# Expert stage of a routed decoder layer: four weight slots, two slots each of gathered rows and of results, two banks of upward products

**Profiler page.** One profiled execution on the slowest core, in us unless ns is written; L12 is line 12 of the kernel. 1 busy time (PEld: TensorE's weight loads), 2 busy tenths in 40 slices (PEclk: granted clock), 3 DMA queues, 4 the chain that ended last, 5 costly groups with the idle time before them and its releaser, 6 DMA issues.

```text
span 1321.1 us, 18600 instructions
## 1 busy us (share of the span) xinstructions
PE 1194.2 (90%) x7009; PEld 953.3 (72%) x7009; DVE 819.8 (62%) x1479; ACT 570.8 (43%) x908; POOL 155.3 (12%) x166
## 2 busy tenths in 40 slices
PE   4789999999997999999999989997599989999966
PEld 1777677677675788999999988884477766666732
DVE  0856566666566445443443555457599988888937
ACT  1733323433334224333333441112288877777832
POOL 1210000000000000000000001110122244433101
PEclk9899999999999999999999989998699999999977
DMA  9542222422222033334335543155599999999764
GB/s 350 222 162 99 86 89 84 147 92 90 83 91 83 27 137 105 127 111 143 112 127 192 191 156 117 65 187 195 183 352 366 371 356 357 360 351 364 278 241 164
DMA packets 59663, 244.78 MB, mean 185 GB/s; under 512 B 8488, under 2 KB 17776, under 8 KB 49098
## 3 DMA queue, kind: packets, MB, share of 16 engines
q1 hardware_dynamic: 51186, 222.42, 46.6%
q0 software_dynamic: 7488, 18.29, 4.2%
q10 hardware_dynamic: 928, 3.28, 0.7%
HBM read 227.07 MB, written 24.72 MB: 191 GB/s over the span
## 4 chain that ended last, share of the span: by engine, by line
PE 70%; DMA 11%; DVE 10%; issue 4%; ACT 3%; SPq 1%; POOL 0%; POOLq 0%; DVEq 0%; ACTq 0%
PE p L1763 13%; PE p L2003 10%; PE p L2121 9%; DMA G<-in_we 8%; PE p L2013 5%; PE psS L2040 4%; PE p L1939 4%; PE psS L2003 3%; PE psS L2140 3%; PE p L2040 3%; PE psS L2013 2%; DMA D<-in_w_qkv 1%; PE psS L1815 1%; PE p L1844 1%; DVE E L1126 1%
## 5 line engine op out<-in xcount | busy, mean ns | idle before, releaser
L1763 PE MATMUL p<-A 128*128 128x512 f32 (+3 forms) x1080 | 258.3, 386 | 10.3 <-DVE A L1137 10.3
L1763 PEld LDWEIGHTS p<-A 128*128 128x128 f32 (+1 forms) x1080 | 174.7, 182 | 61.6 <-DVE A L1137 12.0
L2121 PE MATMUL p<-C 128*96 128x512 f32 x768 | 195.7, 407 | 18.3 <-DVE C L1648 18.3
L2121 PEld LDWEIGHTS p<-C 128*96 128x96 f32 x768 | 123.3, 167 | 75.1 <-issue 27.2
L1538 DVE TENSOR_TENSOR C<-G,C 128x2048 fp32r<-128x2048 f32 x64 | 146.2, 2284 | 28.4 <-ACT C L996 28.1
L2003 PE MATMUL p<-A,B 128*128 128x384 f32 (+1 forms) x864 | 139.9, 320 | 3.1 <-DVE I L1334 3.1
L2003 PEld LDWEIGHTS p<-A,B 128*128 128x128 f32 x864 | 136.7, 188 | 3.3 <-issue 3.3
L996 ACT CAST C<-G 128x2048 fp32r<-128x2048 f32 x62 | 118.7, 1915 | 23.6 <-DMA G<-in_we 15.8
L2140 PE MATMUL psS<-C 128*96 128x512 f32 x384 | 95.9, 398 | 1.9 <-DVE C L1660 1.9
L909 ACT CAST B<-F 128x2048 fp32r<-128x2048 f32 x24 | 45.8, 1910 | 91.8 <-DMA F<-in_lift 91.8
L1413 DVE TENSOR_TENSOR work<-p,work 128x384 f32<-128x384 f32 (+1 forms) x36 | 18.6, 516 | 102.5 <-PE psS L2013 53.2
(11 more groups left out here) (298 smaller groups left out, 1953.0 us busy)
## 6 DMA issues: line engine op xcount, KB each, us to landing
G<-in_we SPq DMA_DIRECT2D x96, 1024.0 KB, 20.1
F<-in_lift SPq DMA_DIRECT2D x24, 1024.0 KB, 5.0
M<-in_w_ada SPq DMA_DIRECT2D x8, 2048.0 KB, 8.2
M<-in_lift SPq DMA_DIRECT2D x24, 512.0 KB, 3.6
M<-in_x SPq DMA_DIRECT2D x18, 512.0 KB, 5.0
M<-in_rope SPq DMA_DIRECT2D x45, 192.0 KB, 2.4
D<-in_w_qkv SPq DMA_DIRECT2D x4, 2048.0 KB, 10.7
M<-y_dram SPq DMA_DIRECT2D x8, 1024.0 KB, 12.2
```

The lines of the kernel that those rows point to most:

```text
L1763: last = mm(out, x[k][:, t0:t0 + rows], y(k), start=k == 0 and j == 0, stop=k == KD - 1 and j == 2)
L2121: last = mm(up_bank[slot][0:CAP, :], x[:, k, :], kcols(w, k), start=k == 0 and j == 0, stop=k == KD - 1 and j == 2)
```

**Old kernel.**

| what | value |
|---|---|
| median of 3 runs | 1322.64 us (1321.33 to 1323.02) |
| profiled execution, its own time | 1322.91 us |
| span of its profile | 1321.1 us |
| PE busy | 1194.2 us (90%) |
| DVE busy | 819.8 us (62%) |
| ACT busy | 570.8 us (43%) |
| POOL busy | 155.3 us (12%) |
| DMA, mean over the span | 185 GB/s |

**Task.**

```python
def _moe(h, w_rg, b_rg, w_re, b_re, w1, w3, w2):
    ...
    g_sel = jnp.argmax(g_logits, axis=-1)
    ...
    top_v, top_i = lax.top_k(e_in, TOP_K_INNER)          # two experts of the row's group
    w_sel = jax.nn.softmax(top_v, axis=-1) * p_group
    ...
    a = jnp.einsum('td,edf->tef', h, w1)                 # 1024 -> 256
    b = jnp.einsum('td,edf->tef', h, w3)                 # 1024 -> 256
    hid = jax.nn.silu(a) * b * comb.astype(h.dtype)[:, :, None]
    return jnp.einsum('tef,efd->td', hid, w2)            # 256 -> 1024
```

**Patch.** A fourth weight slot (`D_e3`, `C_w3`) is laid over memory that held other tiles, and those are moved. Gathered rows have two slots (one in the former routing scratch of `const`), results two slots (in `work`), and the upward products alternate between two PSUM banks. The loops run in fours. The weights of expert 3 are asked for right behind those of expert 2, its w2 before expert 2's w2. A slot is refilled for expert b once the upward products of b-4 are done. A gather for b+2, before for b+3, follows the transposes of b; a result slot is written again two experts later, before three.

```diff
-            _, D_e0, D_e1, D_e2, _ = pieces("G", (8256, 6144, 6144, 6144, 20520), same, F32)
+            _, D_e0, D_e1, D_e2, _, D_e3, _ = pieces("G", (8256, 6144, 6144, 6144, 9216, 6144, 5160), same, F32)
...
-        xg = R4[:, 0:3 * D].rearrange("p (s c) -> p s c", s=3)
-        yb = R2[:, 9 * D:12 * D].rearrange("p (s c) -> p s c", s=3)
+        xg = [hrow, const[:, P:P + D]]
+        yb = work[:, 0:2 * D].rearrange("p (s c) -> p s c", s=2)
...
-        up_bank = (p0, p1, p7)
+        up_bank = (p0, p1)
...
             weights(2, 2)
+            weights(3, 3)
             sp.wait_ge(s["lg_r"], NT + 1)
+            weights2(3, 3)
             sp.wait_ge(s["xg_in0"], 16)
             weights2(2, 2)
 
-            def refill(b, slot, before):
-
-                sp.wait_ge(s["u_done"], 2 * (b - 3) + 1)
+            def refill(b, slot):
+
+                sp.wait_ge(s["u_done"], 2 * (b - 4) + 1)
                 weights13(b, slot, 0)
-                sp.wait_ge(s["u_done"], 2 * (b - 3) + 2)
+                sp.wait_ge(s["u_done"], 2 * (b - 4) + 2)
                 weights13(b, slot, 1)
+
+            def refill2(b, slot):
                 sp.wait_ge(s["s2"], b - 3)
-                weights2(b - 1, before)
...
+                weights2(b, slot)
+
+            refill(4, 0)
+            for b in (5, 6, 7):
+                refill(b, b % 4)
+                refill2(b - 1, (b - 1) % 4)
+            with sp.Fori(2, NE // 4) as b4:
+                for r in range(4):
+                    refill(4 * b4 + r, r)
+                    refill2(4 * b4 + r - 1, (r - 1) % 4)
+            refill2(NE - 1, (NE - 1) % 4)
...
             for b in range(NE):
-                if b + 3 < NE:
+                if b + 2 < NE:
                     pool.wait_ge(s["xgT_t"], b + 1)
-                    gather_block(b + 3, b % 3)
+                    gather_block(b + 2, b % 2)
                 if b >= 2:
-                    scatter_block(b - 2, (b - 2) % 3)
-            scatter_block(NE - 2, (NE - 2) % 3)
-            scatter_block(NE - 1, (NE - 1) % 3)
+                    scatter_block(b - 2, b % 2)
+            scatter_block(NE - 2, 0)
+            scatter_block(NE - 1, 1)
...
             def rows_back(b, slot, st):
                 act.wait_ge(s["s2"], b + 1)
                 if st is not None:
-                    act.wait_ge(s[f"y_st{slot}"], st)
-                nc.scalar.copy(yb[0:CAP, slot].rearrange("p (a c) -> p a c", a=2), psS[0:CAP, :, :]).then_inc(s["y_e"], 1)
...
+                    act.wait_ge(s[f"y_st{slot % 2}"], st)
+                nc.scalar.copy(yb[0:CAP, slot % 2].rearrange("p (a c) -> p a c", a=2), psS[0:CAP, :, :]).then_inc(s["y_e"], 1)
```

More of the change, by code:

```diff
@@ L95, in build @@
         mod_dram = nc.dram_tensor("mod_dram", [9, 6 * D], F32, kind="Internal").ap()
-        bounds = (("R0", 0, 8256), ("R1", 8256, 26688), ("R2", 26688, 39552), ("R3", 39552, 42624), ("R4", 42624, 46720))
+        bounds = (("R0", 0, 8256), ("R1", 8256, 26688), ("R2", 26688, 35904))
         ALL = 47208
@@ L126, in build @@
         with ExitStack() as same:
-            B_lo, _, B_w, _, B_m, _, B_m0, _ = pieces("B", (8256, 8256, 8192, 11200, 3072, 5696, 1024, 1512), same)
-        C_x, C_w0, C_w1, C_w2, _, C_h2, _ = pieces("C", (8256, 6144, 6144, 6144, 13888, 2048, 4584), ctx)
-        R0, R1, R2, R3, R4 = (M[:, a:b] for _, a, b in bounds)
+            B_lo, _, B_w, _, B_m, _, B_m0, _ = pieces("B", (8256, 8256, 8192, 11200, 3072, 1024, 1024, 6184), same)
+        C_x, C_w0, C_w1, C_w2, _, C_w3, _, C_h2, _ = pieces("C", (8256, 6144, 6144, 6144, 9216, 6144, 1024, 2048, 2088), ctx)
+        R0, R1, R2 = (M[:, a:b] for _, a, b in bounds)
         const = sb("const", NC)
@@ L183, in build @@
         krot = [krot0[:, :], work[:, 1152:1152 + P]]
-        G1, A2, B2 = R3[:, 0:D], R3[:, D:2 * D], R3[:, 2 * D:3 * D]
-        xt, hrow = R4[:, 0:D], R4[:, D:2 * D]
+        E3 = 35904
+        G1, A2, B2 = (M[:, E3 + 6 * D + j * D:E3 + 7 * D + j * D] for j in range(3))
+        xt, hrow = M[:, E3 + 3 * D:E3 + 4 * D], M[:, E3 + 9 * D:E3 + 10 * D]
         t1, t2, rot = work[:, 0:384], work[:, 384:768], work[:, 768:1152]
@@ L252, in build @@
         n2row, ojunk = R1[:, 16448:17472], work[:, D:2 * D]
-        h2T = R4[:, 3 * D:4 * D].rearrange("p (k t) -> p k t", k=KD)
+        h2T = M[:, E3 + 5 * D:E3 + 6 * D].rearrange("p (k t) -> p k t", k=KD)
         lg = work[:, 2048:2048 + 9 * NL].rearrange("p (t e) -> p t e", t=9)
@@ L264, in build @@
         rank2 = rc(945, 2)
-        mkA = work[:, 2372:2372 + 18 * NE].rearrange("p (t j e) -> p t j e", t=9, j=2)
-        mk, cum = (R2[:, 12288 + 288 * j:12288 + 288 * (j + 1)].rearrange("p (t e) -> p t e", t=9) for j in range(2))
+        mkA = M[:, E3 + 10 * D:E3 + 10 * D + 18 * NE].rearrange("p (t j e) -> p t j e", t=9, j=2)
+        mk, cum = (work[:, 2372 + 288 * j:2372 + 288 * (j + 1)].rearrange("p (t e) -> p t e", t=9) for j in range(2))
         rank = M[:, 46720:46720 + 288].rearrange("p (t e) -> p t e", t=9)
@@ L271, in build @@
         atpl = [x[:, 0:2 * CAP * (b - a)].rearrange("p (t j c) -> p t j c", j=2, c=CAP)
-                for (a, b), x in zip(PART, (M[:, 25728:26688], R4[:, 0:768]))]
+                for (a, b), x in zip(PART, (M[:, 25728:26688], A2[:, 0:768]))]
         s64 = work[0:CAP, 2976:2976 + 2 * NE]
         slot_y = work[0:CAP, 2048:2048 + NE]
-        cnt, nbx = R4[:, 3400:3432], R4[:, 3432:3464]
+        cnt, nbx = R0[:, 7816:7848], R0[:, 7848:7880]
         SUM_PAD = NE // 2
-        sums = [R4[:, 3264 + (SUM_PAD + NE) * j:3264 + (SUM_PAD + NE) * (j + 1)] for j in range(2)]
+        sums = [R0[:, 7680 + (SUM_PAD + NE) * j:7680 + (SUM_PAD + NE) * (j + 1)] for j in range(2)]
         incl, free = sums[1][:, SUM_PAD:], sums[0][:, SUM_PAD:]
-        emap = R4[0:1, 3136:3136 + NOVER + 1]
+        emap = R0[0:1, 7552:7552 + NOVER + 1]
         thr_t = work[:, D:D + NE * MAXOV].rearrange("p (e j) -> p e j", e=NE)
-        blk_t = work[0:1, 1344:1344 + NOVER * NE].rearrange("p (b e) -> p b e", b=NOVER)
+        blk_t = R1[0:1, 13400:13400 + NOVER * NE].rearrange("p (b e) -> p b e", b=NOVER)
         N2 = 2 * (NT + 1)
@@ L290, in build @@
         past, inblk, atplace, tokblk = r1(8192, NBLK + 1), r1(9216, NBLK), r1(10240, CAP), r1(12288, NBLK)
-        slot_yo = work[0:CAP, 2048:2048 + NOVER]
-        we = [D_e0, D_e1, D_e2]
-        we_lo = [C_w0, C_w1, C_w2]
+        slot_yo = R1[0:CAP, 14080:14080 + NOVER]
+        we = [D_e0, D_e1, D_e2, D_e3]
+        we_lo = [C_w0, C_w1, C_w2, C_w3]
         h13, h2w, h2e = C_x[:, 0:4096], C_h2[:, :], C_x[:, 0:2048]
@@ L310, in build @@
         G2, FG = G1, R0[:, 6528:6528 + D]
-        G2s = work[0:NS, 0:D]
+        G2s = work[0:NS, 2 * D:3 * D]
         yg = R1[:, :].rearrange("p (t j c) -> p t j c", t=NT + 1, j=2)
@@ L371, in build @@
         W13_IN = ("w13_in", "ada_in")
-        W13_AT = (0, (16 * ADA1, 16 * ADA1, 32 * ADA1))
+        W13_AT = (0, (16 * ADA1, 16 * ADA1, 32 * ADA1, 48))
         def w13_in(u, slot):
-            return s[f"{W13_IN[u]}{slot}"]
+            return s["wo_in0" if u and slot == 3 else f"{W13_IN[u]}{slot}"]
         def w13_count(u, slot, n):
@@ L386, in build @@
                   "x1_sq rs2_r h2_r h2_t h2_e h2_st rt_mm lg_r gsh_r gex_r route_r "
-                  "route_mm w13_in0 w13_in1 w13_in2 w2_in0 w2_in1 w2_in2 xg_in0 xg_in1 xg_in2 "
+                  "route_mm w13_in0 w13_in1 w13_in2 w13_in3 w2_in0 w2_in1 w2_in2 w2_in3 xg_in0 xg_in1 "
                   "xgT_t xhi_r xT_r u_done w13_hi w13_lo w2_hi w2_lo hidT_t hidhi_r hidT_r "
-                  "s2 hs hid_r y_e y_st0 y_st1 y_st2 y_done wd_r ys_mm stab_in yg_in0 yg_in1 yg_in2 yg_in3 yg_in4 yg_in5 yg_in6 yg_in7 yg_in8 "
+                  "s2 hs hid_r y_e y_st0 y_st1 y_done wd_r ys_mm stab_in yg_in0 yg_in1 yg_in2 yg_in3 yg_in4 yg_in5 yg_in6 yg_in7 yg_in8 "
                   "ot_hi ot_lo wy_in0 wy_in1 mg_g yo_r out_st0 out_st1").split():
@@ L693, in gather_block @@
             def gather_block(b, slot):
-                pool.indirect_dma_start(out=xg[0:CAP, slot], out_offset=None, in_=h2_dram,
+                pool.indirect_dma_start(out=xg[slot][0:CAP], out_offset=None, in_=h2_dram,
                                         in_offset=bass.IndirectOffsetOnAxis(ap=slotT[:, b:b + 1], axis=0),
@@ L707, in _ @@
             pool.wait_ge(s["h2_st"], 16 * (NT + 1))
-            for b in range(3):
+            for b in range(2):
                 gather_block(b, b)
@@ L1019, in gate @@
                 act.wait_ge(s["u_done"], 2 * b + 2)
-                nc.scalar.activation(sgh, up_bank[slot][0:CAP, 0:DE], ACT.Sigmoid).then_inc(s["hs"], 1)
+                nc.scalar.activation(sgh, up_bank[slot % 2][0:CAP, 0:DE], ACT.Sigmoid).then_inc(s["hs"], 1)
             def hidden_out(b):
@@ L1028, in rows_back, with expert @@
                 if st is not None:
-                    act.wait_ge(s[f"y_st{slot}"], st)
```

(85 more changed lines are left out.)

**After the run.** The edit hardly moved the run time (-0.40%).

The changed kernel takes 1318.48 us (median of 12 runs, 1313.74 to 1324.88) where the kernel before, timed beside it, takes 1323.06 us (12 runs, 1321.33 to 1325.97). The ratio is 0.9960, 95% interval 0.9944 to 0.9975, which is 3.3 to 7.4 us faster. In a second measurement, on one chip with further variants, the same kernel took 1318.35 us (9 runs) against 1324.16 (26 runs), ratio 0.9948 (0.9927 to 0.9970).

The account below looks back on a forecast made before the run. The prediction took the expert stage to be bound by late weights over full DMA engines, TensorE's pace competing. 8.7 us from early weights, perhaps a microsecond from fewer pauses, less a little: 9 us off 1322.6, 1313.5 us, range 1309.0 to 1318.5.

Parts of the forecast that it names:

- Late weights cost 19 us, TensorE's own pace is 9.2 us an expert: Expert stage: TensorE alone would start expert 31 at 1230 us, it starts at 1249.97; some 19 us lost to late weights.
- some ten: Expert stage: the first late weights were to come some ten experts later than in the kernel before.
- Nearly all of 8.7 us reaches the end, plus a microsecond: 9 us: Before the stage: 3.15 MB asked for earlier, 8.7 us at 362 GB/s, nearly all gained; with fewer pauses, 9 us off.
- the sum: Whole kernel: 8.7 us from early weights, perhaps a microsecond from fewer pauses, a little lost at the first gather; 9 us.
- the range: Whole kernel: forecast time between 1309.0 and 1318.5 us, around 1313.5.
- Fewer pauses give a microsecond: Expert stage: fewer pauses of TensorE may add a microsecond to the gain.
- Two slots for gathered rows and for results cost nothing: Expert stage: gathers and scatters get 18.4 us instead of three experts' time; transfers land in 8.6 us median, 20.3 worst.
- The rival, 36 us slower: Expert stage: scatters usually take 20.3 us, ScalarE waits 3 us every second expert; 1359 us; chance of slower 0.07.
- The first gather loses a little to the longer preload: Start of the expert stage: a little time is lost where the longer weight preload touches the first gather; no size given.

**Why the prediction was right in its direction and too large in its size.**

**The main cause.** The kernel is 4.6 us faster in the first comparison (1318.48 against 1323.06 us, ratio 0.9944 to 0.9975) because one expert's 3 MB of weights is moved in the 30 us before the expert stage, where the DMA engines had room (52 GB/s from 930 to 940 us before, 311 with the change). With four slots, but the transfers at the events of the kernel before, it took 1322.47 us beside 1318.35 with the change and 1324.16 before, all on one chip: 4.1 of 5.8 us went with the early transfers. By the profiles the stretch from the stage's first product to expert 31's is 308.0 us before, 299.9 and 300.3 with the change, and 306.5 and 306.6 with the old events: 6.4 us by the early transfers, 1.5 by the rest. What the rest gives is not isolated: by time it is 1.7 us, at the edge of its interval (0.9965 to 1.0001). Most of the gain needs the stretch before the stage: with expert 3 asked for only once the stage's first upward half was done, and all else as with the change, the kernel took 1321.48 us (12 runs), and expert 31 started after 304.9 us.

**Late weights cost 19 us, TensorE's own pace is 9.2 us an expert.** Right. With the change an expert still takes TensorE 9.2 us, but the chain stays with it until 1122 us instead of 1049, so the first late weights come eight experts later, where some ten were said. Up to expert 31 about 12 us are still lost (1243.52 against 964.93 + 29 x 9.2 = 1231.7).

**Nearly all of 8.7 us reaches the end, plus a microsecond: 9 us.** This step failed, in its size. The 8.7 were 3.15 MB at 362 GB/s, the rate in the full stage. The 3.15 MB did come: from 870 us to the stage's first product the changed kernel moves 17.0 and 17.2 MB in its two profiles, the kernel before 13.9. Mis-sized is what they were said to be worth at the end: 6.4 us at expert 31 and 4.1 us by time, where the sum had 8.7. Two things bear on this. First, a byte was cheaper than at 362 GB/s, which is the rate with the 4 KB rows of gathers and scatters in between. In the hole, with weights alone, the same engines reach 416 GB/s (920 to 930 us), at which 3.15 MB are 7.6 us. And letting each gather bring all 96 rows, 3.9 MB more in the stage, cost about 2 us of time, 4.6 in the profile, and not the 10.7 that they come to at 362 GB/s. So a load freed from such a stage needn't be worth its bytes at the mean rate. Second, the end of the stage isn't full: from 1200 to 1240 us the changed kernel's DMA share is 0.92 at 336 GB/s. How the missing part divides between these isn't shown. The measured 1318.48 us lie 0.02 us inside the range's upper end, with half of the forecast gain: that the range held is luck.

**Fewer pauses give a microsecond.** Not shown. TensorE's pauses do get fewer (273.6 us busy from 960 to 1240 us against 265.2), but the clock granted in that stretch is 0.99 of full speed either way. At the stage's end it can even be low: in the first profile it fell to half (1.2 GHz) just behind the start of the last downward product, which took 4.56 us where it took 3.00 before. In the second profile of the same kernel it took 3.00, and with the old events it took 3.00 once and 4.57 once, though TensorE had waited 1.9 to 2.0 us ahead of it in all of these. So this comes and goes, and can be part of why the runs of a kernel lie some us apart. The Trainium skill says in "TensorE: Matmul & The Clock Gate", section "What's actually happening", that the chip judges TensorE's activity on a schedule of its own, which doesn't restart with the kernel, so that the same kernel meets the low clock at other products from run to run; the 3.00 and 4.56 us agree with that.

**Two slots for gathered rows and for results cost nothing.** Right. In the stage the scatters land in 8.3 us at the median, 10.3 at worst, and ScalarE never waits for a result slot; no wait for a bank of upward products shows either. The rival, 36 us slower, took 20.3 us as a scatter's worst case. That was a misreading: 20.3 us is a load that reads the results back after the stage, and no scatter of the kernel before took over 11.1, well inside two experts' 18.4 us.

**The first gather loses a little to the longer preload.** The gather does land later, in 4.6 us instead of 4.2, but the preload isn't shown to be why: with the old events, and so without it, it took 4.9 and 4.7 us.

**What the prediction didn't see.** SyncE now sits in its issues, for up to 9.4 us, and the chain of waits shows these issues where before it showed transfers. It looks as if a queue were in the way. Whether it holds part of the gain back isn't settled. With w2 issued on another queue the kernel took 1327.43 us, 9 us longer, while w2 landed in 9.9 us and the upward halves, needed sooner, in 32.5; but SyncE's issues still took up to 5.4 us, so the blocking itself was never removed. One queue in the order of need is the better of these two arrangements.

**Open.** The stage gains 8.1 and 7.7 us up to expert 31 in the two profiles, against a single profile of the kernel before, and the whole kernel 4.6 and 5.8 us by its medians (intervals 3.3 to 7.4 and 4.0 to 9.7). The clock at the end explains up to 1.6 us where it falls. The time before the stage varies from run to run: its first product was at 943.6 and 940.0 us in two profiles of the same kernel, and at 942.0 before. Which DMA engine lags, and by what, wasn't settled.

**What to carry to other kernels.**

Another buffer in a stage that is bound by transfers is worth the bytes that it lets move into a stretch where the DMA engines idle, and hardly anything besides: look for that stretch first, and check that the issue can fire in it. Price the bytes by an upper and a lower rate, that of a stretch with the same kind of transfer alone and that of the full stage, and take even that for an upper bound of the gain: here 3.15 MB gave 6.4 us up to the last expert, where the two rates say 7.6 and 8.7. Read a worst case by what it belongs to: a summary over a buffer can mix its scatters with its later reads. When an issue blocks under a full queue, don't split the stream over two queues unless the order of service may change.

**What the runs showed of the hardware that was not expected.**

- A DMA share of about 1.0 was reached at 352 to 373 GB/s in the changed kernel's stage (windows of 40 us from 960 to 1200 us) and at 416 GB/s with weight transfers alone. The stage took 3.9 MB more for 4.6 us in the profile, where 362 GB/s would give 10.7. A share of 1.0 doesn't show that there is no room.
- The 16 engines drift apart in the changed kernel: by the updates of its semaphore, a 1 MB transfer's first engine ends 1 to 2 us ahead of its last one before the stage, 11 to 14 us near 1050 us, and 16 to 21 us from 1070 to 1220 us.
- In the changed kernel 28 of the 38 issues on SyncE with seven or eight 1 MB transfers of its queue outstanding, by the semaphores' updates, took over 1 us, up to 9.4; in the kernel before 4 of 96 issues did, 1.65 us at most. With only upward halves on SyncE's queue 24 of the 33 issues with five or six outstanding did, up to 5.4 us.
- Transfers on two hardware queues were not served by age: 9.9 us to landing on the nearly empty queue, 32.5 us on the full one.
